# Attention stage: bulk loads issued from ScalarE, softmax sums inverted on VectorE without a trip through memory, and three of five low halves on GpSimd

## The chip, the cores and the metric

The kernel runs on one core of one Trainium2 chip. The time is device microseconds of one execution, the median of several runs; the profile is that of one further execution, with a time of its own.

## The reference

One encoder layer over two sequences of 1024 and 512 tokens (1536 together), width 1024, all in float32. An input projection feeds an mLSTM branch and an attention branch; gates merge them and an output projection and a norm end the layer. Only the attention branch matters here. It has 16 query heads of size 64 and 4 key and value heads, each shared by 4 query heads:

```python
def attend(qb):
    sc = jnp.einsum('bqkgd,bskd->bkgqs', qb, ka) * scale
    pr = jax.nn.softmax(sc, axis=-1)
    return jnp.einsum('bkgqs,bskd->bqkgd', pr, va)
...
y_a = (att * jax.nn.silu(z_a.astype(f32))).astype(x.dtype) @ w_ao
```

## The kernel before

Four stages follow each other with a barrier between them: `project`, `attend`, `mlstm`, `finish`. The change lies in `attend`. Float32 products are made there from a high and a low half: TensorE multiplies high by high, low by high and high by low.

The attention is cut into chunks of 512 queries of one head, three to a head, and each chunk into pairs of key tiles (two tiles of 128 keys): 2 pairs for the chunk of the short sequence, which comes first in its head, and 4 for each of the other two. That makes 10 pairs to a head and 160 in all, and 48 chunks. Two heads form a slot of 20 pairs; there are 8 slots, and queries, keys, values and gate of a slot lie in buffers of which there are two.

Of each pair TensorE does three steps: "peak" (2 matmuls of keys against queries into the one buffer `top`, L1895), "scores" (4 matmuls, transposed, L1909 and L1911) and "values" (6 matmuls, L1926 to L1928). VectorE takes the maximum of `top` (L1841, L1844); the next "peak" waits for it. Maxima of a chunk are transposed, sent to memory ("send max", L1764) and fetched into one row of `q_high` ("fetch max", L1771), so that the scores come out with the maximum subtracted. ScalarE then makes the exponentials (L1868) and their high half (L1873), VectorE or GpSimd the low half `p_lo` (L1853, L1809). 64 columns of ones beside the values make rows 64 to 127 of the result the sums, all 64 alike. ScalarE copies the result out ("fold", L1878). The sums then travel: row 64 is sent to memory, fetched as 128 x 4 numbers, inverted on VectorE (L1859), sent back, and fetched as 64 equal rows (`spread`); GpSimd multiplies by the inverse ("normalise", L1816) and by the gate (L1821), and SP stores.

`attention_plan` gives every step a due time in ticks of one pair, and each engine runs its steps in the order of these times, whatever the real time. "Peak" runs `LEAD` = 6 pairs ahead of "scores", "values" 2.5 ticks behind. All loads and small transfers are issued by SP, in that one order: "load q and k" (5 transfers, 3456 KB) and "load v and gate" (3 transfers, 1536 KB) stand between the small ones.

Of the kernel before, what the change touches and what calls it, by code (L numbers as in the profile page):

```python
# [1630 lines left out]
POOL_PAIRS = tuple(t for t in range(NPAIR) if t % 5 in (1, 3))  # L1631
LEAD, VALUE_AT = 6, 2.5


def attention_plan():

    plan = {e: [] for e in ("sp", "pool", "act", "dve", "pe")}

    def at(engine, tick, kind, n):
        plan[engine].append((tick, kind, n))  # L1640

    for t, (hd, c, ci, first, i, count) in enumerate(attention_pairs()):
        at("pe", t - LEAD + 0.35, "peak", t)
        at("dve", t - LEAD + 0.8, "maximum", t)
        at("pe", t, "scores", t)
        at("act", t + 0.4, "exponent", t)
        at("act", t + 0.85, "high", t)
        at("pool" if t in POOL_PAIRS else "dve", t + 1.3, "low", t)
        at("pe", t + VALUE_AT, "values", t)
        if i == count - 1:  # L1650
            at("dve", t - LEAD + 0.9, "turn maximum", ci)
            at("sp", t - LEAD + 1.3, "send max", ci)
            at("sp", t - LEAD + 2.1, "fetch max", ci)
            done = t + VALUE_AT
# [12 lines left out]
    for steps in plan.values():  # L1667
        steps.sort(key=lambda step: step[0])
    return plan


def attend(nc, p_feat, stacks, v_stacks, g_att, peaks, sums):

    with Scope(nc, "t") as sc:
# [16 lines left out]
        tot, inv = (sc.sb(n, [P, 2, CH // P]) for n in ("tot", "inv"))  # L1691
# [7 lines left out]
        head_loaded, rest_loaded, low_loaded, v_loaded = (sc.sems(n, 2) for n in (  # L1699
            "head_loaded", "rest_loaded", "low_loaded", "v_loaded"))  # L1700
# [5 lines left out]
        sums_sent, sums_loaded = sc.sems("sums_sent", 2), sc.sems("sums_loaded", 2)  # L1706
        inv_made, inv_sent, inv_loaded = sc.sem("inv_made"), sc.sems("inv_sent", 2), sc.sems("inv_loaded", 2)
# [27 lines left out]
        with nc.Block() as block:  # L1735

            @block.sync
            def _(sp):
                for _, kind, n in plan["sp"]:
                    if kind == "load q and k":  # L1740
                        b, hd, kv = n % 2, HEADS_SLOT * n, HEADS_SLOT * n // GRP
                        if n >= 2:

                            sp.wait_ge(scored, CREDIT + SLOT_PAIRS * (n - 1))
                        sp.dma_start(k_high[b][:].bitcast(F32), stacks[HA + kv]).then_inc(head_loaded[b], 16)
                        sp.dma_start(q_full[b][:, 0, :].bitcast(F32), stacks[hd]).then_inc(head_loaded[b], 16)
                        sp.dma_start(k_low[b][0:DA, :].bitcast(F32), stacks[HA + KVA + kv, 0:DA, :]).then_inc(low_loaded[b], 16)
                        sp.dma_start(q_high[b][0:DA, :, :].bitcast(F32),
                                     stacks[hd:hd + 2, 0:DA, :].rearrange("n p t -> p n t")).then_inc(low_loaded[b], 16)
                        sp.dma_start(q_full[b][:, 1, :].bitcast(F32), stacks[hd + 1]).then_inc(rest_loaded[b], 16)  # L1750
                    elif kind == "load v and gate":
                        b, kv = n % 2, HEADS_SLOT * n // GRP
                        if n >= 2:

                            sp.wait_ge(gated, CREDIT + NCI // NSLOT * (n - 1))
                        for dst, cut in ((v_high, slice(0, DA)), (v_low, slice(DA, P))):
                            sp.dma_start(dst[b][:, :, 0:DA].bitcast(F32), v_stacks[:, kv, cut].rearrange("(t p) d -> p t d", p=P))\
                                .then_inc(v_loaded[b], 16)
                        row = R_ZA + HEADS_SLOT * DA * n
                        sp.dma_start(gate[b][:], p_feat[row:row + HEADS_SLOT * DA, :].rearrange("(n p) t -> p n t", p=DA))\  # L1760
                            .then_inc(v_loaded[b], 16)
                    elif kind == "send max":
# [11 lines left out]
                    elif kind == "send sums":  # L1774
                        sp.wait_ge(folded, CREDIT + n + 1)
                        sp.dma_start(sums[0, n:n + 1, :], num[n % NUMS][DA:DA + 1, :]).then_inc(sums_sent[n % 2], 16)
                    elif kind == "fetch sums":
                        sp.wait_ge(sums_sent[n % 2], landed(n))
                        sp.dma_start(tot[:, n % 2, :], sums[0, n].rearrange("(p j) -> p j", p=P)).then_inc(sums_loaded[n % 2], 16)
                    elif kind == "send inverse":  # L1780
                        sp.wait_ge(inv_made, CREDIT + n + 1)
                        sp.dma_start(sums[1, n].rearrange("(p j) -> p j", p=P), inv[:, n % 2, :]).then_inc(inv_sent[n % 2], 16)
                    elif kind == "fetch inverse":
                        sp.wait_ge(inv_sent[n % 2], landed(n))
                        if n >= 2:
                            sp.wait_ge(normed, CREDIT + n - 1)
                        sp.dma_start(spread[n % 2][:], sums[1, n:n + 1, :].to_broadcast([DA, CH])).then_inc(inv_loaded[n % 2], 16)
# [8 lines left out]
            def _(pool):  # L1796
# [7 lines left out]
                for _, kind, n in plan["pool"]:  # L1804
                    if kind == "low":

                        pool.wait_ge(gated, CREDIT + pool_steps_before("gate", kind, n))
                        pool.wait_ge(hi_made, CREDIT + n + 1)
                        nc.gpsimd.tensor_sub(p_lo[n % RINGW][:], prob[n % RINGP][:], p_hi[n % RINGW][:].bitcast(F32))\  # L1809
                            .then_inc(lo_pool, 1)  # L1810
                    elif kind == "normalise":
                        pool.wait_ge(lo_pool, CREDIT + pool_steps_before("low", kind, n))
                        pool.wait_ge(inv_loaded[n % 2], landed(n))
                        if n >= 2:
                            pool.wait_ge(stored[n % 2], landed(n - 2))
                        nc.gpsimd.tensor_mul(att[n % 2][:], num[n % NUMS][0:DA, :], spread[n % 2][:]).then_inc(normed, 1)  # L1816
                    elif kind == "gate":
                        hd, c = chunk_of[n]
                        pool.wait_ge(normed, CREDIT + n + 1)
                        pool.wait_ge(v_loaded[slot_of_head(hd)], CREDIT + 48 * (hd // (2 * HEADS_SLOT) + 1))  # L1820
                        nc.gpsimd.tensor_mul(att[n % 2][:], att[n % 2][:], gate[slot_of_head(hd)][:, hd % 2, chunk_cut(c)])\  # L1821
                            .then_inc(gated, 1)

            @block.vector
            def _(dve):
# [8 lines left out]
                for _, kind, n in plan["dve"]:  # L1834
# [20 lines left out]
                    elif kind == "invert":  # L1855
                        dve.wait_ge(sums_loaded[n % 2], landed(n))
                        if n >= 2:
                            dve.wait_ge(inv_sent[n % 2], landed(n - 2))
                        nc.vector.reciprocal(inv[:, n % 2, :], tot[:, n % 2, :]).then_inc(inv_made, 1)  # L1859

            @block.scalar
            def _(act):
                for _, kind, n in plan["act"]:
                    if kind == "exponent":
# [378 lines left out]
def encoder_layer(nc, x, w_in, b_if, norm_pre, q_gain, k_gain, w_mo, w_ao, w_out, norm_final, rope, y):  # L2243
# [10 lines left out]
    peaks, sums = scratch("peaks", NCI, P, BLOCK), scratch("sums", 2, NCI, CH)  # L2254
    attend(nc, p_feat, stacks, v_stacks, g_att, peaks, sums)
# [37 lines left out]
```

## Time and profile before

| | us |
|---|---|
| median of 3 runs | 2613.01 (2611.56 to 2614.57) |
| the profiled execution | 2623.4 |
| its span in the trace | 2621.6 |
| attention, first "peak" to last "fold" | 1271.5 to 1907.5 |

The page gives TensorE 2323.8 us busy (89% of the span), VectorE 1530.6, ScalarE 1192.4, GpSimd 1071.4. A busy share is a mean over four stages that are bound by different things; what counts for this change is what TensorE waits for inside the attention stage. Durations in rows are in us or ns as each view says; an idle time in brackets is that of the engine just before the instruction, with what ended it.

### The profile page before, as it was taken

To read this page: it belongs to the slowest core of one execution; us is meant where nothing else is said; L and a number is where in the kernel's file an instruction comes from. 1 tells how busy PE (TensorE), PEld (TensorE's weight loads), DVE (VectorE), ACT (ScalarE), POOL (GpSimd) and SP (SyncE) were. 2 spreads that over 40 slices of the span, in tenths; PEclk is the share of its full clock that TensorE was granted. 3 is DMA by queue.
4 is the path that set the end of the run, shared out by engine and by line. 5 is a ranking of instruction groups with operands and counts; after the bars stand their busy time and mean duration, and the time that the engine had idled before them with its cause. 6 is when DMAs were issued, how large, how long until landed. Compare 5 with 4: busy or idle time off the path is not lost. (4 is left out here: it accounts for less than half of the span.)

```text
span 2621.6 us, 35201 instructions
## 1 busy us (share of the span) xinstructions
PE 2323.8 (89%) x13621; PEld 2111.3 (81%) x13621; DVE 1530.6 (58%) x1766; ACT 1192.4 (45%) x1572; POOL 1071.4 (41%) x548
## 2 busy tenths in 40 slices
PE   5999999999999999999488677787949995999998
PEld 5999999999999999999366555565639884888887
DVE  6576776776666777765355455565648883113222
ACT  4235643455334553453165455565737873211121
POOL 2455555554445555554145344454610001533320
PEclk9999999999999999999698888898969997999999
DMA  3334444556343345442533443433144533753332
GB/s 122 115 129 145 136 146 164 166 210 216 128 157 127 114 142 176 154 156 103 157 82 64 98 100 75 101 71 80 27 130 140 161 123 117 246 181 129 121 134 83
DMA packets 242261, 342.46 MB, mean 131 GB/s; under 512 B 57760, under 2 KB 131328, under 8 KB 242096
## 3 DMA queue, kind: packets, MB, share of 16 engines
q1 hardware_dynamic: 216528, 286.20, 36.2%
q10 hardware_dynamic: 25568, 54.01, 5.4%
q8 instruction: 109, 1.79, 0.3%
q14 instruction: 56, 0.46, 0.1%
HBM read 232.81 MB, written 107.35 MB: 130 GB/s over the span
## 5 line engine op out<-in xcount | busy, mean ns | idle before, releaser
L601 POOL TENSOR_TENSOR a_w_lo<-a_raw,a_w_hi 128x1024 fp32r<-128x1024 f32 (+1 forms) x152 | 394.2, 2594 | 321.3 <-ACT a_w_hi L938 321.1
L1060 PE MATMUL a_acc<-a_w_hi,a_act_hi 128*128 128x256 f32 (+1 forms) x1512 | 435.8, 288 | 11.2 <-DVE a_stage L772 8.5
L1061 PE MATMUL a_acc<-a_w_lo,a_act_hi 128*128 128x256 f32 (+1 forms) x1512 | 431.3, 285 | 0.0
L1062 PE MATMUL a_acc<-a_w_hi,a_act_lo 128*128 128x256 f32 (+1 forms) x1512 | 431.1, 285 | 0.0
L1060 PE MATMUL a_acc<-a_act_hi,a_w_hi 128*128 128x384 f32 x1120 | 382.0, 341 | 16.5 <-DVE a_stage L772 12.2
L1062 PE MATMUL a_acc<-a_act_hi,a_w_lo 128*128 128x384 f32 x1120 | 376.1, 336 | 0.0
L1061 PE MATMUL a_acc<-a_act_lo,a_w_hi 128*128 128x384 f32 x1120 | 376.0, 336 | 0.0
L938 ACT ACTIVATE a_w_hi<-a_raw 128x1024 fp32r<-128x1024 f32 (+1 forms) x190 | 201.5, 1060 | 329.5 <-PE a_acc L1062 322.7
L1060 PEld LDWEIGHTS a_acc<-a_w_hi,a_act_hi 128*128 128x128 f32 x1512 | 292.7, 194 | 13.1 <-issue 9.5
L1061 PEld LDWEIGHTS a_acc<-a_w_lo,a_act_hi 128*128 128x128 f32 x1512 | 292.7, 194 | 0.0
L1062 PEld LDWEIGHTS a_acc<-a_w_hi,a_act_lo 128*128 128x128 f32 x1512 | 292.6, 194 | 0.0
L1868 ACT ACTIVATE t_prob<-t_scr 128x1024 f32<-128x1024 f32 x160 | 164.4, 1027 | 226.7 <-PE t_scr L1911 224.6
L1841 DVE TENSOR_REDUCE t_nmax<-t_top 128x1 f32<-128x1024 f32 x128 | 156.1, 1219 | 182.5 <-PE t_top L1895 182.4
L772 DVE TENSOR_TENSOR a_stage<-a_parts,a_acc 128x768 f32<-128x768 f32 (+2 forms) x152 | 144.1, 948 | 164.1 <-PE a_acc L1062 163.8
L1060 PEld LDWEIGHTS a_acc<-a_act_hi,a_w_hi 128*128 128x128 f32 x1120 | 211.4, 189 | 20.9 <-issue 16.0
L1909 PE MATMUL t_scr<-t_q_full,t_k_high 128*128 128x512 f32 x320 | 135.3, 423 | 99.1 <-DMA t_q_high<-peaks 98.9
L1061 PEld LDWEIGHTS a_acc<-a_act_lo,a_w_hi 128*128 128x128 f32 x1120 | 211.6, 189 | 0.0
L1062 PEld LDWEIGHTS a_acc<-a_act_hi,a_w_lo 128*128 128x128 f32 x1120 | 211.4, 189 | 0.0
L2122 POOL TENSOR_TENSOR f_w_lo<-f_raw,f_w_hi 128x512 fp32r<-128x512 f32 x48 | 63.2, 1346 | 355.6 <-ACT f_w_hi L2138 355.6
L601 POOL TENSOR_TENSOR a_w_lo<-a_rest,a_w_hi 128x1024 fp32r<-128x1024 f32 (+1 forms) x38 | 104.1, 2740 | 223.6 <-ACT a_w_hi L938 223.6
L1809 POOL TENSOR_TENSOR t_p_lo<-t_prob,t_p_hi 128x1024 fp32r<-128x1024 f32 x64 | 153.5, 2398 | 77.4 <-ACT t_p_hi L1873 73.8
L1816 POOL TENSOR_TENSOR t_att<-t_num,t_spread 64x512 f32<-64x512 f32 x48 | 61.8, 1288 | 277.7 <-issue 267.0
(226 smaller groups left out, 5430.0 us busy)
## 6 DMA issues: line engine op xcount, KB each, us to landing
a_raw<-w_in SPq DMA_DIRECT2D x56, 1024.0 KB, 5.4
p_feat<-a_stage ACTq DMA_DIRECT2D x40, 768.0 KB, 4.8
stacks<-a_guest SPq DMA_DIRECT2D x72, 256.0 KB, 2.5
a_raw<-w_in SPq DMA_DIRECT2D x32, 512.0 KB, 4.8
p_tok<-a_stage ACTq DMA_DIRECT2D x20, 768.0 KB, 3.7
t_q_full<-stacks SPq DMA_DIRECT2D x16, 768.0 KB, 11.1
m_raw<-p_feat SPq DMA_DIRECT2D x24, 512.0 KB, 4.0
f_stage<-p_feat SPq DMA_DIRECT2D x12, 1024.0 KB, 6.3
```

The lines of the kernel that those rows point to most:

```text
L601: nc.gpsimd.tensor_sub(slot_of(w_lo, r, b), weights_of(r, b), slot_of(w_hi, r, b).bitcast(F32))\
L772: ins = nc.vector.tensor_add(out, known[:, :, skip:], a[:, :, skip:])
L938: nc.scalar.activation(slot_of(w_hi, r, b), weights_of(r, b), ACT.Copy).then_inc(hi_made, 1)
L1060: nc.tensor.matmul(out, s_hi, m_hi, start=begin, stop=False)
L1061: nc.tensor.matmul(out, s_hi, m_lo, start=False, stop=False)
L1062: last = nc.tensor.matmul(out, s_lo, m_hi, start=False, stop=end)
L1809: nc.gpsimd.tensor_sub(p_lo[n % RINGW][:], prob[n % RINGP][:], p_hi[n % RINGW][:].bitcast(F32))\
L1816: nc.gpsimd.tensor_mul(att[n % 2][:], num[n % NUMS][0:DA, :], spread[n % 2][:]).then_inc(normed, 1)
L1841: nc.vector.tensor_reduce(out=nmax[:, ci % 2, i:i + 1], in_=top[:].rearrange("p a b -> p (a b)"), axis=AX.X, op=ALU.max, negate=True).then ...
L1868: nc.scalar.activation(prob[n % RINGP][:], scr[n % 2][:], ACT.Exp).then_inc(exp_made, 1)
L1909: nc.tensor.matmul(scr[n % 2][:, j, :], k_high[b][:, keys], q_full[b][:, hd % 2, chunk_cut(c)], start=True, stop=False)
L2122: nc.gpsimd.tensor_sub(w_lo[cut], raw[:, k % (KT // 2), :], w_hi[cut].bitcast(F32))\
```

## The change

The loads of queries, keys, values and gate go from SP's queue to ScalarE's; the key and query loads of a slot are cut in two each, so that the short sequence's columns come first (7 transfers instead of 5). The four transfers of a chunk's sums go away: VectorE inverts all 64 equal rows, 512 columns, from `num` straight into `spread`. GpSimd multiplies by the gate first and by the inverse second, and the store waits for the second. GpSimd makes the low half of pairs 0, 2 and 4 of five instead of 1 and 3. `LEAD` becomes 8.

```diff
-POOL_PAIRS = tuple(t for t in range(NPAIR) if t % 5 in (1, 3))
-LEAD, VALUE_AT = 6, 2.5
+POOL_PAIRS = tuple(t for t in range(NPAIR) if t % 5 in (0, 2, 4))
+LEAD, VALUE_AT = 8, 2.5
...
             at("act", done + 0.6, "fold", ci)
-            at("sp", done + 0.9, "send sums", ci)
-            at("sp", done + 1.7, "fetch sums", ci)
-            at("dve", done + 2.5, "invert", ci)
-            at("sp", done + 2.7, "send inverse", ci)
-            at("sp", done + 3.5, "fetch inverse", ci)
-            at("pool", done + 4.4, "normalise", ci)
-            at("pool", done + 4.5, "gate", ci)
-            at("sp", done + 5.5, "store", ci)
+            at("pool", done + 0.9, "gate", ci)
+            at("dve", done + 0.9, "invert", ci)
+            at("pool", done + 2.1, "normalise", ci)
+            at("sp", done + 3.0, "store", ci)
     for s in range(NSLOT):
-        at("sp", (s - 1) * SLOT_PAIRS + 0.5 if s else -2 * LEAD, "load q and k", s)
-        at("sp", (s - 1) * SLOT_PAIRS + VALUE_AT + 5.9 if s else -LEAD, "load v and gate", s)
+        at("act", (s - 1) * SLOT_PAIRS + 1.5 if s else -2 * LEAD, "load q and k", s)
+        at("act", (s - 1) * SLOT_PAIRS + VALUE_AT + 6.2 if s else -2 * LEAD, "load v and gate", s)
...
-                        sp.wait_ge(gated, CREDIT + n + 1)
+                        sp.wait_ge(normed, CREDIT + n + 1)
                         sp.dma_start(g_att[hd * DA:(hd + 1) * DA, chunk_cut(c)], att[n % 2][:]).then_inc(stored[n % 2], 16)
...
+                    elif kind == "gate":
+                        hd, c = chunk_of[n]
+                        pool.wait_ge(lo_pool, CREDIT + pool_steps_before("low", kind, n))
+                        pool.wait_ge(folded, CREDIT + n + 1)
...
+                        nc.gpsimd.tensor_mul(att[n % 2][:], num[n % NUMS][0:DA, :], gate[slot_of_head(hd)][:, hd % 2, chunk_cut(c)])\
+                            .then_inc(gated, 1)
                     elif kind == "normalise":
                         pool.wait_ge(lo_pool, CREDIT + pool_steps_before("low", kind, n))
...
+                        pool.wait_ge(inv_made, CREDIT + n + 1)
+                        nc.gpsimd.tensor_mul(att[n % 2][:], att[n % 2][:], spread[n % 2][:]).then_inc(normed, 1)
...
                     elif kind == "invert":
-                        dve.wait_ge(sums_loaded[n % 2], landed(n))
+                        dve.wait_ge(folded, CREDIT + n + 1)
                         if n >= 2:
-                            dve.wait_ge(inv_sent[n % 2], landed(n - 2))
-                        nc.vector.reciprocal(inv[:, n % 2, :], tot[:, n % 2, :]).then_inc(inv_made, 1)
+                            dve.wait_ge(normed, CREDIT + n - 1)
+                        nc.vector.reciprocal(spread[n % 2][:], num[n % NUMS][DA:P, :]).then_inc(inv_made, 1)
...
+                    if kind == "load q and k":
...
+                            act.wait_ge(scored, CREDIT + SLOT_PAIRS * (n - 1))
+                        for t, loaded in ((slice(SEQS[0], T), tail_loaded), (slice(0, SEQS[0]), head_loaded)):
+                            act.dma_start(k_high[b][:, t].bitcast(F32), stacks[HA + kv, :, t]).then_inc(loaded[b], 16)
+                            act.dma_start(q_full[b][:, 0, t].bitcast(F32), stacks[hd, :, t]).then_inc(loaded[b], 16)
...
+                    elif kind == "load v and gate":
...
+                            act.wait_ge(gated, CREDIT + NCI // NSLOT * (n - 1))
+                            act.wait_ge(valued, CREDIT + SLOT_PAIRS * (n - 1))
...
                         if n % SLOT_PAIRS == 0:
+                            pe.wait_ge(tail_loaded[b], CREDIT + 32 * (use + 1))
+                        if n % SLOT_PAIRS == 2:
                             pe.wait_ge(head_loaded[b], CREDIT + 32 * (use + 1))
```

## Rows read from the trace of the kernel before

**Rows 1.** Waits of PE by total, 1302 to 1907 us: total, times, longest.

```profile
PE t_scr L1909 <- DMA t_q_high<-peaks: 95.4, 21, 15.1
PE t_top L1895 <- DVE t_nmax L1841: 31.0, 9, 4.7
```

**Rows 2.** Timeline of PE: start, duration, instruction, idle before and its end.

```profile
1381.79 0.80 PE L1909 MATMUL t_scr<-t_q_full,t_k_high 128*128 128x512 f32 x1 [13.10 <-DMA t_q_high<-peaks]
...
1402.36 0.62 PE L1895 MATMUL t_top<-t_k_high,t_q_full 128*128 128x512 f32 x2
...
1405.08 0.62 PE L1895 MATMUL t_top<-t_k_high,t_q_full 128*128 128x512 f32 x2
```

**Rows 3.** Timeline of SP's queue, 1355 to 1390 us: issue of transfers.

```profile
1365.16 0.43 SPq L1745 DMA_DIRECT2D t_k_high<-stacks  x1
...
1367.74 0.75 SPq L1750 DMA_DIRECT2D t_q_full<-stacks  x1
...
1369.12 0.65 SPq L1771 DMA_DIRECT2D t_q_high<-peaks  x1
```

**Rows 4.** A stretch behind these issues: busy us, PEclk, DMA share, GB/s.

```profile
1369.20:1382.00 12.80, 0.21 (x1) 0.21 (x2) 0.00 (x0) 0.12 (x1) 0.00 (x0) 0.66 0.95 250
```

**Rows 5.** Reciprocals on DVE by line: duration ns min/median/max.

```profile
L1859 DVE RECIPROCAL t_inv<-t_tot x48: 134/177/180, 1316.6 to 1912.7; 128x4 f32<-128x4 f32 x48
...
L1479 DVE RECIPROCAL m_inv<-m_inv x12: 203/203/204, 1973.4 to 2187.2; 128x8 f32<-128x8 f32 x12
...
L881 DVE RECIPROCAL a_rope_stat<-a_rope_stat x12: 262/266/272, 167.7 to 1132.3; 128x20 f32<-128x20 f32 x12
```

**Rows 6.** Groups by line and shape, 1260 to 1925 us: busy, mean ns.

```profile
L1868 ACT ACTIVATE t_prob<-t_scr 128x1024 f32<-128x1024 f32 x160 | 164.4, 1027 | 226.7 <-PE t_scr L1911 224.6
L1841 DVE TENSOR_REDUCE t_nmax<-t_top 128x1 f32<-128x1024 f32 x128 | 156.1, 1219 | 182.5 <-PE t_top L1895 182.4
L1809 POOL TENSOR_TENSOR t_p_lo<-t_prob,t_p_hi 128x1024 fp32r<-128x1024 f32 x64 | 153.5, 2398 | 77.4 <-ACT t_p_hi L1873 73.8
...
L1816 POOL TENSOR_TENSOR t_att<-t_num,t_spread 64x512 f32<-64x512 f32 x48 | 61.8, 1288 | 277.7 <-issue 267.0 <-DMA t_spread<-sums 10.6
...
L1850 DVE STREAM_TRANSPOSE t_nmax_t<-t_nmax 128x32 f32<-128x32 f32 x48 | 10.1, 211 | 1.7
```

**Rows 7.** Timeline of POOL (first row) and of DVE.

```profile
1739.83 2.39 POOL L1809 TENSOR_TENSOR t_p_lo<-t_prob,t_p_hi 128x1024 fp32r<-128x1024 f32 x1
...
1741.02 2.28 DVE L1853 TENSOR_TENSOR t_p_lo<-t_prob,t_p_hi 128x1024 fp32r<-128x1024 f32 x1 [0.46 <-ACT t_p_hi L1873]
...
1747.03 1.23 DVE L1853 TENSOR_TENSOR t_p_lo<-t_prob,t_p_hi 128x1024 fp32r<-128x1024 f32 x1 [0.46 <-ACT t_p_hi L1873]
```

**Rows 8.** Timeline of ACT and its queue, 395 to 402 us.

```profile
396.37 1.05 ACT L938 ACTIVATE a_w_hi<-a_raw 128x1024 fp32r<-128x1024 f32 x1
396.43 0.43 ACTq L970 DMA_DIRECT2D p_feat<-a_stage  x1
```

**Rows 9.** Timeline of PE at two stalls outside attention.

```profile
478.47 0.41 PE L1060 MATMUL a_acc<-a_act_hi,a_w_hi 128*128 128x384 f32 x1 [1.63 <-DVE a_stage L772]
...
607.34 0.41 PE L1060 MATMUL a_acc<-a_act_hi,a_w_hi 128*128 128x384 f32 x1 [2.08 <-DVE a_stage L772]
```

**Rows 10.** The 6 us behind three stalls: busy us by engine, PEclk, DMA.

```profile
478.40:484.40 6.00, 5.93 (x34) 5.96 (x35) 6.00 (x4) 2.81 (x3) 4.50 (x3) 1.00 0.52 170
...
607.30:613.30 6.00, 5.96 (x25) 5.99 (x26) 4.14 (x2) 1.72 (x2) 5.92 (x4) 0.72 0.15 14
...
1381.80:1387.80 6.00, 6.00 (x16) 4.78 (x17) 2.97 (x2) 2.08 (x2) 4.55 (x3) 0.58 0.11 25
```

**Rows 11.** Timeline: PE's start of the second chunk, last fold, last store.

```profile
1302.45 0.80 PE L1909 MATMUL t_scr<-t_q_full,t_k_high 128*128 128x512 f32 x1 [8.04 <-DMA t_q_high<-peaks]
...
1906.87 0.60 ACT L1878 ACTIVATE t_num<-t_out 128x512 f32<-128x512 f32 x1 [6.41 <-PE t_out L1928]
...
1920.58 0.47 SPq L1791 DMA_DIRECT2D g_att<-t_att  x1
```

More of the change, by code:

```diff
@@ L1669, in attention_plan, with attend @@
     return plan
-def attend(nc, p_feat, stacks, v_stacks, g_att, peaks, sums):
+def attend(nc, p_feat, stacks, v_stacks, g_att, peaks):
     with Scope(nc, "t") as sc:
@@ L1690, in attend @@
         att = [sc.sb(f"att{b}", [DA, CH]) for b in range(2)]
-        tot, inv = (sc.sb(n, [P, 2, CH // P]) for n in ("tot", "inv"))
         nmax, nmax_t = (sc.sb(n, [P, 2, BLOCK]) for n in ("nmax", "nmax_t"))
@@ L1698, in attend @@
             "k_zeroed", "k_edged", "q_edged", "v_edged", "max_zeroed"))
-        head_loaded, rest_loaded, low_loaded, v_loaded = (sc.sems(n, 2) for n in (
-            "head_loaded", "rest_loaded", "low_loaded", "v_loaded"))
+        tail_loaded, head_loaded, rest_loaded, low_loaded, v_loaded = (sc.sems(n, 2) for n in (
+            "tail_loaded", "head_loaded", "rest_loaded", "low_loaded", "v_loaded"))
         peaked, max_made, max_turned = (sc.sem(n) for n in ("peaked", "max_made", "max_turned"))
@@ L1705, in attend @@
         valued, folded = sc.sem("valued"), sc.sem("folded")
-        sums_sent, sums_loaded = sc.sems("sums_sent", 2), sc.sems("sums_loaded", 2)
-        inv_made, inv_sent, inv_loaded = sc.sem("inv_made"), sc.sems("inv_sent", 2), sc.sems("inv_loaded", 2)
+        inv_made = sc.sem("inv_made")
         normed, gated, stored = sc.sem("normed"), sc.sem("gated"), sc.sems("stored", 2)
@@ L1739, in _ @@
                 for _, kind, n in plan["sp"]:
[L1740 to L1762, printed above, removed]
+                    if kind == "send max":
                         sp.wait_ge(max_turned, CREDIT + n + 1)
@@ L1773, in _ @@
                             .then_inc(max_loaded[n % 2], 16)
[L1774 to L1787, printed above, removed]
                     elif kind == "store":
                         hd, c = chunk_of[n]
-                        sp.wait_ge(gated, CREDIT + n + 1)
+                        sp.wait_ge(normed, CREDIT + n + 1)
                         sp.dma_start(g_att[hd * DA:(hd + 1) * DA, chunk_cut(c)], att[n % 2][:]).then_inc(stored[n % 2], 16)
@@ L1807, in _ @@
                         pool.wait_ge(gated, CREDIT + pool_steps_before("gate", kind, n))
+                        pool.wait_ge(normed, CREDIT + pool_steps_before("normalise", kind, n))
                         pool.wait_ge(hi_made, CREDIT + n + 1)
@@ L1810, in _ @@
                             .then_inc(lo_pool, 1)
+                    elif kind == "gate":
+                        hd, c = chunk_of[n]
+                        pool.wait_ge(lo_pool, CREDIT + pool_steps_before("low", kind, n))
+                        pool.wait_ge(folded, CREDIT + n + 1)
+                        pool.wait_ge(v_loaded[slot_of_head(hd)], CREDIT + 48 * (hd // (2 * HEADS_SLOT) + 1))
+                        if n >= 2:
+                            pool.wait_ge(stored[n % 2], landed(n - 2))
+                        nc.gpsimd.tensor_mul(att[n % 2][:], num[n % NUMS][0:DA, :], gate[slot_of_head(hd)][:, hd % 2, chunk_cut(c)])\
+                            .then_inc(gated, 1)
                     elif kind == "normalise":
                         pool.wait_ge(lo_pool, CREDIT + pool_steps_before("low", kind, n))
[L1813 to L1822, printed above, removed]
+                        pool.wait_ge(gated, CREDIT + pool_steps_before("gate", kind, n))
+                        pool.wait_ge(inv_made, CREDIT + n + 1)
+                        nc.gpsimd.tensor_mul(att[n % 2][:], att[n % 2][:], spread[n % 2][:]).then_inc(normed, 1)
             @block.vector
@@ L1863, in _ @@
                 for _, kind, n in plan["act"]:
-                    if kind == "exponent":
+                    if kind == "load q and k":
+                        b, hd, kv = n % 2, HEADS_SLOT * n, HEADS_SLOT * n // GRP
+                        if n >= 2:
+                            act.wait_ge(scored, CREDIT + SLOT_PAIRS * (n - 1))
+                        for t, loaded in ((slice(SEQS[0], T), tail_loaded), (slice(0, SEQS[0]), head_loaded)):
+                            act.dma_start(k_high[b][:, t].bitcast(F32), stacks[HA + kv, :, t]).then_inc(loaded[b], 16)
+                            act.dma_start(q_full[b][:, 0, t].bitcast(F32), stacks[hd, :, t]).then_inc(loaded[b], 16)
+                        act.dma_start(k_low[b][0:DA, :].bitcast(F32), stacks[HA + KVA + kv, 0:DA, :]).then_inc(low_loaded[b], 16)
+                        act.dma_start(q_high[b][0:DA, :, :].bitcast(F32),
+                                      stacks[hd:hd + 2, 0:DA, :].rearrange("n p t -> p n t")).then_inc(low_loaded[b], 16)
+                        act.dma_start(q_full[b][:, 1, :].bitcast(F32), stacks[hd + 1]).then_inc(rest_loaded[b], 16)
+                    elif kind == "load v and gate":
+                        b, kv = n % 2, HEADS_SLOT * n // GRP
+                        if n >= 2:
+                            act.wait_ge(gated, CREDIT + NCI // NSLOT * (n - 1))
+                            act.wait_ge(valued, CREDIT + SLOT_PAIRS * (n - 1))
+                        for dst, cut in ((v_high, slice(0, DA)), (v_low, slice(DA, P))):
+                            act.dma_start(dst[b][:, :, 0:DA].bitcast(F32), v_stacks[:, kv, cut].rearrange("(t p) d -> p t d", p=P))\
+                                .then_inc(v_loaded[b], 16)
+                        row = R_ZA + HEADS_SLOT * DA * n
+                        act.dma_start(gate[b][:], p_feat[row:row + HEADS_SLOT * DA, :].rearrange("(n p) t -> p n t", p=DA))\
+                            .then_inc(v_loaded[b], 16)
+                    elif kind == "exponent":
                         act.wait_ge(scored, CREDIT + n + 1)
@@ L2253, in encoder_layer @@
     project(nc, x, w_in, norm_pre, b_if, rope, q_gain, k_gain, p_feat, p_tok, stacks, v_stacks, neg_max, columns, bounce, blocks)
-    peaks, sums = scratch("peaks", NCI, P, BLOCK), scratch("sums", 2, NCI, CH)
-    attend(nc, p_feat, stacks, v_stacks, g_att, peaks, sums)
+    peaks = scratch("peaks", NCI, P, BLOCK)
+    attend(nc, p_feat, stacks, v_stacks, g_att, peaks)
     mlstm(nc, p_feat, p_tok, neg_max, columns, g_mem)
```

## The prediction

> **What bounds the kernel now.** I read the page first. TensorE is busy for most of the span, but the chain that ended last reaches back only into the final stage, so what matters for this change must come from the attention stage alone. There I asked for TensorE's waits. From 1302 us, where the second chunk's scores begin, to the last values, two waits make up nearly all the idle time: 95.4 us for the fetched maxima and 31.0 us for VectorE's maximum [rows 1]. The timeline shows where they lie. In the flow one "peak" follows the other by 1405.08 - 1402.36 = 2.72 us, 12 matmuls of 0.227 us with no idle time [rows 2]. Once in every slot the flow breaks: SP issues the five loads of queries and keys from 1365.16 to 1368.49 and the next "fetch max" at 1369.12 [rows 3], and TensorE starts again at 1381.79 after 13.10 us of idling [rows 2]. In that gap the DMA engines are 95% busy at 250 GB/s [rows 4]: the small fetch stands behind the bulk loads in one queue. The 31.0 us are the same thing at second hand. They fall where values and gate are loaded, when the fetch of the sums is late, VectorE's "invert" waits for it, and the next maximum stands behind "invert".
>
> From 1302.45 to 1906.87, where the last fold begins [rows 11], are 604.4 us. The 158 pairs left by then would take 158 x 2.72 = 429.8 us in the flow. So 174.6 us are lost: 126.4 in the two waits, and the rest in short ones and in the clock, since after a long stall the granted clock was 0.58 over 6 us [rows 10], that is 84% of the time at 1.2 instead of 2.4 GHz, or 2.5 us lost.
>
> **The change part by part.** *Loads on ScalarE's queue.* The small transfers no longer stand behind the loads in a queue, and two more pairs of lead give them 5.4 us more. I take the 126.4 us and the clock loss as gone. No row shows bulk loads on one queue beside small transfers on the other; the bounds are nothing left and the full old wait less the lead, 13.1 - 5.4 = 7.7 us in each of seven slots (54 us), and I take nothing, since 5.4 us of lead come on top of a pipeline in which the fetch was barely late elsewhere. The Trainium skill speaks against me: "DMA: Bandwidth & Descriptors", section "Issuing engines are not separate DMA queues", says that transfers from any issuing engine run on the same 16 DMA engines and that a second issuer saves only issue time. By that sentence alone the 54 us would stay; the same page's section "Queues, rings and completion order" has each engine take turns between queues, by which they would go. No run here shows which.
>
> What ScalarE pays: five issues took 3.33 us on SP [rows 3], seven take about 2 x 0.43 more with gaps, 4.1 us. An issue can run while ScalarE's engine works (0.43 us from 396.43, inside an instruction from 396.37 to 397.42 [rows 8]), so 1.03 us of it hide under the exponential just ahead [rows 6]. Some 3.0 us remain. Behind them stand the high half and the fold; the low half on VectorE waits for the one and "invert" for the other, the next maximum stands behind both, and TensorE's "peak" waits for that. The stall grows past 5 us, long enough for the clock: I add 1.5 of the 2.5 us above, as the next stall swallows some. 7 x 4.5 = 32 us (bounds 0 and 7 x 6.6 = 46). The loads of values and gate come where VectorE is behind ScalarE anyway: nothing, and about 3 us a slot without that cover.
>
> *The inverse.* This is the large cost. VectorE's reciprocal took 177 ns for 4 columns, 203 for 8, 266 for 20 [rows 5]. From 8 to 20 that is 5.25 ns a column, from 4 to 8 6.5. For 512 columns: 266 + 492 x 5.25 = 2849 ns, or 3464 at 6.5. The low bound is one column at the rate of the maximum, 1219 / 1024 = 1.19 ns [rows 6], 0.61 us. I take 2.87 us, since three widths agree on the slope. It is paid 48 times, in VectorE's order.
>
> Whether it reaches TensorE follows from one buffer. "Peak" is done 0.62 us after it starts [rows 2], the maximum takes 1.22, and the next "peak" waits for it. In the flow the maximum ends 0.88 us before the next "peak" is due, so VectorE can fit in about 2.72 + 0.88 - 1.22 - 0.1 (the hop) = 2.3 us between two maxima before "peak" is late. Now lay out ten pairs in the plan's new order. After pair 1 VectorE does a transposition (0.21 [rows 6]), a low half (1.14 once the neighbouring instructions overlap; the row says 1.23 [rows 7]) and an "invert": 4.2 us, 1.9 too much, and 0.3 for the low half's input: 2.2. After pair 3 the same with its input ready: 1.9. After pair 7 a transposition and an "invert", 3.1, plus 0.9 in which "invert" waits for the fold (the values come 1.8 us behind "peak"): 1.7. So 5.8 us per head; 15 heads, 87 us; the last head has hardly any maxima left.
>
> The clock after these: a stall of 1.63 us left it at 1.00 for the next 6 us, one of 2.08 us brought it to 0.72, or 1.7 us lost [rows 9, 10]. With stalls of 1.7 to 2.2 us I take one full loss per head of the three, less what the next stall hides: 1.0 us x 16 = 16 us (bounds 0 and 48 x 1.7 = 82).
>
> *Three of five low halves on GpSimd.* Per head 6 x 2.40 + 6 x 1.29 = 22.1 us [rows 6] in 33 us: not the bound, and each low half is ready before its values. A low half on VectorE lasts 2.28 instead of 1.23 us when GpSimd is in one (1739.83 to 1742.22, [rows 7]); in the layout this strikes about once a head behind pair 8, where there is room. Nothing; without that room it would cost the 1.05 us. SP's four transfers a chunk go at no gain of their own: SP bounds nothing else.
>
> *Ends.* The first wait for the second chunk, 8.04 us [rows 11], is a fetch behind the values' load; two more "peaks" now come ahead of it. Between 0 and 8, I take 4 off. At the end the fold (done at 1907.47) was 13.1 us ahead of the last store's issue at 1920.58 [rows 11]. Now it is the inverse, one GpSimd multiplication and three hops: 2.87 + 1.29 + 0.3 = 4.5; 8.6 off.
>
> **The sum.** 429.8 + 87 + 32 + 16 = 564.8 against 604.4: 39.6 less. With 4 and 8.6: 52 us. From the profiled 2623.4 that is 2571; the median of the runs lies 10.4 lower, so 2561, and I say 2560.
>
> **Rivals.** *The reciprocal is cheap*, about 0.6 us: the 87 and the 16 vanish, 2457. Three widths speak against it.
> *The transfers still queue*: 54 us come back, 2614. The busy DMA engines [rows 4] speak for it, the added lead against it.
> *The clock falls at every inverse*: instead of 16 us 82, 2626, slower than before. It decides once a stall costs over (52 + 16) / 48 = 1.4 us of clock. The one row at 2.08 us speaks for it, that two of the three stalls are shorter against it.
> *The inverse shuts GpSimd out*, as the low half does: GpSimd would need 22.1 + 1.1 for gaps + 4 x 1.14 + 3 x 2.87 = 36.4 us a head against 33.0 and the clock's 1.0, 2.4 x 16 = 38 more, 2598. Only an instruction with two inputs shows it so far. On this the Trainium skill, "SBUF — State Buffer", section "Who interferes with whom", says that a VectorE instruction with at most one SBUF input, outside the two-port modes, does not contend with GpSimd; by it this rival would not occur.
>
> **Chances.** My forecast 0.60, with a range of its own from 2525 to 2600; cheap reciprocal 0.08; queueing 0.12; clock 0.12; GpSimd shut out 0.08. A difference under 0.2% (5 us) is about what a measurement of this kernel can't tell from none. The queueing case falls on all three sides by 0.04 each, and of the forecast's 0.60 I set 0.02 each aside for no change and slower, where its small terms all fall badly. Faster: 0.56 + 0.08 + 0.08 + 0.04 = 0.76; same 0.02 + 0.04 = 0.06; slower 0.02 + 0.04 + 0.12 = 0.18. The range, 2495 to 2625, leaves out the cheap reciprocal and most of the clock's case.
>
> **What would show it.** Right: 48 reciprocals of 64x512 near 2.87 us; waits of "peak" for VectorE's maximum near 120 us in place of 31; the wait for fetched maxima under 15 us; a stall of 5 us or more once a slot at the seven issues on ScalarE's queue. Wrong: reciprocals under 1 us, long waits for fetched maxima in the slots, or a granted clock in the stage well under 0.95 (the forecast leaves 2 x (16 + 7 x 1.5) = 53 us at half speed in 565).

## The result and the profile after

The changed kernel took 2587.24 us (median of its runs, 2586.41 to 2590.35) against 2613.01: ratio 0.9904, 95% interval 0.9882 to 0.9927. It is faster by 25.8 us, 1%, within the range given, but a little under half of the 53 us forecast. A second measurement of the same two kernels gave 0.9886 (below, first experiment).

The profiled execution took 2587.24 us as well. The head of its page:

```profile
span 2585.4 us, 35066 instructions
PE 2315.5 (90%) x13621; PEld 2109.0 (82%) x13621; DVE 1616.7 (63%) x1734; ACT 1189.8 (46%) x1572; POOL 1149.5 (44%) x580
```

VectorE has 86 us more work and is still busy for 63% only; what it costs TensorE isn't seen there. TensorE's waits show it, from the second chunk's scores at 1294.90 us to the last fold at 1879.22 (engine, waiting line, releaser: total, times, longest; line numbers differ from kernel to kernel, L1802 and L1805 are VectorE's two lines for the maximum here):

```profile
PE t_top L1882 <- DVE t_nmax L1805: 57.1, 15, 6.4
PE t_top L1882 <- DVE t_nmax L1802: 50.6, 31, 2.1
PE t_out L1913 <- POOL t_p_lo L1768: 5.4, 4, 2.1
```

Against [rows 1]: the wait for fetched maxima is gone from the list, and the wait of "peak" for VectorE's maximum has grown from 31.0 to 107.7 us. The same stretch as a window (length, then busy us and count of PE, PEld, DVE, ACT and POOL, granted clock, DMA share, GB/s):

```profile
1294.90:1879.20 584.30, 470.39 (x1893) 369.06 (x1891) 423.07 (x308) 353.45 (x365) 365.57 (x190) 0.94 0.32 74
```

The stretch fell from 604.4 us [rows 11] to 584.3. It began 7.6 us earlier (1294.90 for 1302.45). From the last fold to the next stage's first matmul, at 1900.22, are 21.0 us, where they were 29.3. Together that is 36.0 us, and the two spans differ by 36.2.

The operation that was in dispute, by its line (count: duration ns min/median/max, first and last start, shape):

```profile
L1820 DVE RECIPROCAL t_spread<-t_num x48: 3347/3348/3351, 1304.5 to 1879.8; 64x512 f32<-64x512 f32 x48
```

It takes 3.35 us. Two heads of TensorE's timeline, only "peaks" and not all of them; in brackets the idle time ahead:

```profile
1449.73 1.22 PE L1882 MATMUL t_top<-t_k_high,t_q_full 128*128 128x512 f32 x2 [5.92 <-DVE t_nmax L1805]
...
1458.55 0.73 PE L1882 MATMUL t_top<-t_k_high,t_q_full 128*128 128x512 f32 x2 [1.51 <-DVE t_nmax L1802]
...
1466.84 0.61 PE L1882 MATMUL t_top<-t_k_high,t_q_full 128*128 128x512 f32 x2
...
1471.44 0.74 PE L1882 MATMUL t_top<-t_k_high,t_q_full 128*128 128x512 f32 x2 [1.72 <-DVE t_nmax L1802]
1474.34 0.62 PE L1882 MATMUL t_top<-t_k_high,t_q_full 128*128 128x512 f32 x2
...
1485.15 0.73 PE L1882 MATMUL t_top<-t_k_high,t_q_full 128*128 128x512 f32 x2 [2.49 <-DVE t_nmax L1805]
...
1493.01 0.73 PE L1882 MATMUL t_top<-t_k_high,t_q_full 128*128 128x512 f32 x2 [2.12 <-DVE t_nmax L1802]
...
1507.54 0.74 PE L1882 MATMUL t_top<-t_k_high,t_q_full 128*128 128x512 f32 x2 [1.72 <-DVE t_nmax L1802]
```

Three stalls a head, one per inverse, as the plan's order gives them. In the first head, where a slot's loads are issued, the first stall is 5.92 us. Its cause is on ScalarE, on VectorE and on SP (timeline; ACTq and SPq are the engines' queues):

```profile
1438.41 1.03 ACT L1853 ACTIVATE t_prob<-t_scr 128x1024 f32<-128x1024 f32 x1 [0.60 <-PE t_scr L1898]
1438.42 0.34 ACTq L1831 DMA_DIRECT2D t_k_high<-stacks  x1
...
1441.42 1.38 ACTq L1836 DMA_DIRECT2D t_q_full<-stacks  x1
1442.90 1.06 ACT L1858 ACTIVATE t_p_hi<-t_prob 128x1024 fp32r<-128x1024 f32 x1 [3.46 <-PE t_out L1915]
```

```profile
1444.00 1.23 DVE L1814 TENSOR_TENSOR t_p_lo<-t_prob,t_p_hi 128x1024 fp32r<-128x1024 f32 x1 [3.66 <-ACT t_p_hi L1858]
1445.25 3.35 DVE L1820 RECIPROCAL t_spread<-t_num 64x512 f32<-64x512 f32 x1
1448.52 1.16 DVE L1805 TENSOR_REDUCE t_nmax<-t_top 128x2 f32<-128x1024 f32 x1
```

```profile
1440.36 0.32 SPq L1736 DMA_DIRECT2D peaks<-t_nmax_t  x1
1448.32 0.61 SPq L1743 DMA_DIRECT2D t_q_high<-peaks  x1
```

The first two of seven issues and part of the third run under the exponential, which ends at 1439.44; the rest hold ScalarE until 1442.90 (the view names a matmul as the releaser of those 3.46 us; the queue's rows show the issues). The low half, the inverse and the next maximum each start as the one before ends. The last pair of rows is a surprise: under the loads the send of the maxima took 8 us until "fetch max" could be issued, where the median send lands in 1.4. That is still a wait for bulk transfers, in another queue; the lead hides it from TensorE.

### The profile page after: what moved, and what is told of

Read it like the earlier page. It is cut to its first block and busy times, and to the rows that moved or that the text cites. A ratio compares the mean times of both kernels' runs of the same rounds, so it can differ in the third digit from the quotient of the medians.

```text
span 2585.4 us, 35066 instructions
## 1 busy us (share of the span) xinstructions
PE 2315.5 (90%) x13621; PEld 2109.0 (82%) x13621; DVE 1616.7 (63%) x1734; ACT 1189.8 (46%) x1572; POOL 1149.5 (44%) x580
## 3 DMA queue, kind: packets, MB, share of 16 engines
q1 hardware_dynamic: 167536, 238.71, 28.3%
## 5 line engine op out<-in xcount | busy, mean ns | idle before, releaser
L1768 POOL TENSOR_TENSOR t_p_lo<-t_prob,t_p_hi 128x1024 fp32r<-128x1024 f32 x96 | 234.7, 2445 | 155.8 <-ACT t_p_hi L1858 153.3
L1882 PE MATMUL t_top<-t_k_high,t_q_full 128*128 128x512 f32 x320 | 114.1, 440 | 134.3 <-DVE t_nmax L1805 63.7
L1802 DVE TENSOR_REDUCE t_nmax<-t_top 128x1 f32<-128x1024 f32 x128 | 154.4, 1207 | 91.9 <-PE t_top L1882 91.9
L1882 PEld LDWEIGHTS t_top<-t_k_high,t_q_full 128*128 128x128 f32 x320 | 60.3, 204 | 168.8 <-DVE t_nmax L1802 74.4
```

The costliest lines, as they stand in the source:

```text
L1802: nc.vector.tensor_reduce(out=nmax[:, ci % 2, i:i + 1], in_=top[:].rearrange("p a b -> p (a b)"), axis=AX.X, op=ALU.max, negate=True).then ...
L1882: ins = nc.tensor.matmul(top[:, half, :], q_full[b][:, hd % 2, q * P:(q + 1) * P], k_high[b][:, keys:keys + CH], start=True, stop=True)
```

## The experiments

The theory: the inverse in VectorE's order makes the stalls, the issues on ScalarE make them longer once a slot, and the transfers no longer matter. The rivals: the loads still compete with small transfers; the low halves on GpSimd or the lead decide; the inverse shuts GpSimd out. Ratios are to the kernel before in the same set of runs. The sets' medians of before differ (2623.27 for e1 to e4, 2613.86 for a0, e5, e6 and e10, 2612.88 for the others but b0), so between sets ratios are compared; one thousandth is 2.6 us.

**Both kernels again.** a0 is the changed kernel, b0 the one before.

> The changed kernel itself, beside the kernel before on the chip of this set. Theory (part of the 36 us between the two profiled executions is a difference between chips): 22 to 30 us faster than before, a ratio of 0.989 to 0.992. Rival (the timed runs of before were the odd ones): 34 us faster or more, under 0.987.

> The kernel before once more, for a second trace of it. The first profiled execution took 2623.4 us, 10.4 more than the median of the runs timed with it; the two traces of the changed kernel lie within 2 us of their medians. Theory (that one execution was slow where transfers are waited for, so that the forecast's base held some 10 us that no edit removes): about 2613 us, with some 10 us less in the attention stage's waits behind the loads or in the clock there, and the same everywhere else. Rival (profiling adds 10 us to this kernel): 2622 us or more again, with the same waits.

a0: 2584.9 us, 29.0 us under before, ratio 0.9886 (0.9871 to 0.9900), at the edge of what was expected. b0: 1.0002 (0.9990 to 1.0013). The second trace of before has the same stretch (waits, then window):

```profile
PE t_scr L1909 <- DMA t_q_high<-peaks: 90.8, 14, 14.4
PE t_top L1895 <- DVE t_nmax L1841: 30.7, 9, 5.0
PE t_out L1926 <- POOL t_p_lo L1809: 6.1, 7, 2.3
```

```profile
1301.48:1896.90 595.42, 475.37 (x1896) 371.11 (x1896) 335.43 (x340) 354.50 (x364) 284.73 (x155) 0.90 0.34 77
```

It takes 595.4 us, not 604.4, and its other stages last as long as before. So the 10.4 us by which the first profiled execution stood above the median lay almost wholly in the stage that the prediction worked out. Against b0 the changed kernel's gain is 595.4 - 584.3 = 11.1 us in the flow, 1301.48 - 1294.90 = 6.6 at the start and 28.3 - 21.0 = 7.3 at the end: 25.0, where the medians differ by 25.8.

**Is it the inverse?** e1 puts a copy in its place, e10 inverts 8 of the 512 columns.

```diff
e1: -  nc.vector.reciprocal(spread[n % 2][:], num[n % NUMS][DA:P, :])
    +  nc.vector.tensor_copy(spread[n % 2][:], num[n % NUMS][DA:P, :])
e10:+  nc.vector.reciprocal(spread[n % 2][:, 0:8], num[n % NUMS][DA:P, 0:8])
```

> The changed kernel with a plain copy of the 64 rows of sums into the inverse's place, so that the attention is not divided by its sums. Theory (the inverse's 3.35 us in VectorE's order takes back most of the gain): the waits of peak for the maximum fall from 121 us to under 50 (start-up and the issues on ScalarE's queue stay), the clock stays up, and the kernel is 90 to 115 us faster than with the inverse, 2470 to 2500. Rival (the loads on ScalarE's queue take it back): under 40 us faster, above 2545.

> The changed kernel with the inverse of 8 columns only in place of 512 (the other columns of the divisor stay at one, so most of the attention is not divided by its sums). Theory (the length of the inverse between two maxima is the cost): an instruction of 0.2 us fits the 2.3 us that VectorE has, peak waits for the maximum only at the start and at the loads' issue, under 50 us in all, and the kernel is 85 to 115 us faster than the changed one. Rival (the wait for the fold, not the length, holds VectorE): under 50 us faster, with waits of a microsecond left at every chunk.

e1: 2517.12 us, ratio 0.9608 (0.9585 to 0.9630), 73 to 77 us below the changed kernel, short of the theory's 90. The copy isn't a clean stand-in:

```profile
L1820 DVE COPY t_spread<-t_num x48: 422/1404/2624, 1305.8 to 1809.1; 64x512 f32<-64x512 f32 x48
```

The 422 ns are those of copies that began with GpSimd idle. The others began inside a GpSimd instruction and ended some 0.3 us behind its end: one ran from 1331.23 to 1332.63 us, GpSimd's from 1330.56 to 1332.35. The reciprocal never left 3347 to 3351 ns, though GpSimd was in an instruction during part of every one of the 48. And GpSimd's low half took 2.34 to 2.41 us beside an inverse, as it did without one, but 3.05 to 3.21 beside VectorE's low half, which has two inputs. The Trainium skill, "SBUF — State Buffer", section "Who interferes with whom", says that a copy can enter a mode in which VectorE and GpSimd lock each other out, and that an instruction with at most one SBUF input outside such modes does not contend; the copy and the reciprocal of this kernel agree with it. For the prediction it settles a rival: the inverse doesn't shut GpSimd out, nor GpSimd the inverse.

e10: 2500.57 us, 0.9564 (0.9548 to 0.9580), 84.3 us below a0 on the same chip. The inverse costs that much, just under the theory's span; the forecast had 87 + 16 = 103. Its waits (1294 to 1794 us) and its window:

```profile
PE t_top L1884 <- DVE t_nmax L1807: 18.3, 7, 2.8
PE t_top L1884 <- DVE t_nmax L1804: 14.7, 17, 1.6
PE t_scr L1898 <- DMA t_q_high<-peaks: 8.6, 6, 3.2
PE t_out L1915 <- POOL t_p_lo L1768: 4.8, 4, 2.1
```

```profile
1294.60:1793.70 499.10, 452.21 (x1893) 356.60 (x1891) 303.54 (x308) 352.74 (x366) 377.64 (x190) 0.98 0.38 86
```

Seven waits of 2.6 us are the slots' seven issues. Of the 17 that make 14.7 us, 14 stand behind the three issues of values and gate, some 2 us a slot: the prediction had them at nothing while VectorE is late anyway and at about 3 us without that cover. The waits for fetched maxima and low halves, 13.4 us, weren't in the forecast, by which the stretch without the inverse would be 429.8 + 32 = 462 us. In the changed kernel the inverse's stalls stand in the place of most of this: there TensorE waits for no fetched maximum, and the stall behind the issues of values and gate is 1.72 us, as it is in a head without them.

**Is it the loads?** e2 leaves out the loads of slots 2 to 7. e8 issues the ten transfers of a slot one to a pair.

```diff
e2: +  if n >= 2 and kind in ("load q and k", "load v and gate"):
    +      continue
e8: -  at("act", (s - 1) * SLOT_PAIRS + 1.5 if s else -2 * LEAD, "load q and k", s)
    -  at("act", (s - 1) * SLOT_PAIRS + VALUE_AT + 6.2 if s else -2 * LEAD, "load v and gate", s)
    +  for i in range(10):
    +      at("act", (s - 1) * SLOT_PAIRS + 1.5 + i if s else -2 * LEAD, "load", (s, i))
```

> The changed kernel without the bulk loads of slots 2 to 7: those slots compute with what slots 0 and 1 loaded, so the result is not the reference's. Theory: only the issue on ScalarE goes, once in each of six slots, 3.4 us and some 1.5 us of clock: 25 to 35 us faster, 2552 to 2562. Rival (loads in flight cost more than their issue, by crowding out the small transfers): 60 us faster or more, under 2530.

> The changed kernel with the ten load issues of a slot spread over ten ticks, one behind each exponential, in place of seven and three in a row. Theory (the issues hide under an exponential one at a time): the stall of 5.9 us once a slot falls to the 2.5 us of the other heads, 20 to 35 us faster than the changed kernel. Rival (the transfers, not the issues, hold ScalarE or the small fetches): within 8 us.

e2: 0.9780 (0.9762 to 0.9798), 28 to 32 us under the changed kernel; e8: 2562.62 us, 0.9811 (0.9795 to 0.9828), 20 to 24 under it. No stall in e8's stretch is longer than 2.5 us. By the ratios, spreading the issues gets back some three quarters of what leaving the loads out does; in the profiles the stretch is 557.1 us with all loads spread and 563.3 with those of six slots left out. So most of what the loads cost the changed kernel is the issues in a row on ScalarE, and little of it the bytes.

**The parts by themselves, in the kernel before.** e3 moves the loads to ScalarE's queue (with the changed kernel's cut in seven and due times) and leaves `LEAD` 6, the sums' trip and the low halves; e4 inverts in place and leaves the loads on SP.

```diff
e3: -  at("sp", (s - 1) * SLOT_PAIRS + 0.5 if s else -2 * LEAD, "load q and k", s)
    +  at("act", (s - 1) * SLOT_PAIRS + 1.5 if s else -2 * LEAD, "load q and k", s)
e4: -  at("dve", done + 2.5, "invert", ci)
    +  at("dve", done + 0.9, "invert", ci)
...
    +  nc.vector.reciprocal(spread[n % 2][:], num[n % NUMS][DA:P, :])
```

> The kernel before with the bulk loads alone moved to ScalarE's queue (in the changed kernel's pieces and at its due times); the sums still travel through memory, GpSimd makes two of five low halves, lead of 6 pairs. Theory: the waits for fetched maxima and for the sums behind the loads go, the issue on ScalarE stays, no inverse: 90 to 130 us faster than before, 2485 to 2525, and so faster than the whole change. Rival (small transfers still wait for the DMA engines that the loads fill): within 30 us of before.

> The kernel before with the inverse alone made in place from 64 rows of 512 columns (gate first, then inverse); loads stay on SP's queue, two of five low halves, lead of 6. Theory: the waits for fetched maxima stay at 80 us or more and the inverse adds its stalls, less the 31 us that waited for the sums: slower than before by 20 to 80 us, 2630 to 2690. Rival (the way through memory was what cost): 30 us faster than before or more.

e3: 2581.37 us, 0.9846 (0.9828 to 0.9864), 40 us faster than before, between the theory's 90 or more and the rival's 30 or less. e4: 2613.37 us, 0.9963 (0.9951 to 0.9975), 10 us faster, where the theory had it slower and the rival 30 us or more faster. Both expectations missed, and the loads alone do more than the whole change. Waits of e3, 1290 to 1880 us, the last one VectorE's, and then that wait of VectorE in the kernel before, 1302 to 1907 us:

```profile
PE t_scr L1913 <- DMA t_q_high<-peaks: 26.4, 21, 5.6
PE t_top L1899 <- DVE t_nmax L1819: 24.9, 9, 4.3
PE t_top L1899 <- DVE t_nmax L1822: 19.4, 6, 4.3
PE t_out L1930 <- POOL t_p_lo L1787: 18.3, 18, 2.8
DVE t_inv L1837 <- DMA t_tot<-sums: 110.0, 36, 9.2
```

```profile
DVE t_inv L1859 <- DMA t_tot<-sums: 59.0, 28, 5.9
```

With the loads moved the wait for fetched maxima falls from over 90 to 26 us. The late maxima don't go: they are 24.9 + 19.4 = 44.3 us where there were 31.0. VectorE's "invert" waits 110.0 us for the fetched sums, 51 more than before, and the next maximum stands behind it: one "invert" waited 5.47 us until 1553.67, and "peak" started at 1556.15 after 3.19 us of idling. All stalls of 2.5 us and more follow the issues of a slot's loads, as before. So the small transfers of the sums are late beside the loads in another queue too, and the late maxima that came from them go only with the trip itself. Waits of e4, 1290 to 1910 us:

```profile
PE t_scr L1893 <- DMA t_q_high<-peaks: 69.2, 7, 11.7
PE t_top L1879 <- DVE t_nmax L1825: 52.8, 24, 2.5
PE t_top L1879 <- DVE t_nmax L1828: 24.2, 15, 1.7
```

The queue's stall stays, and VectorE's is 77.0 us where the sums' trip had 31. Why it gains all the same its one profile doesn't settle: that execution was the slowest of its ten, 8.7 us above the median, and its span of 2620.3 us is no shorter than that of before.

**Low halves and lead.** e5 is the changed kernel with two low halves of five on GpSimd, e6 with `LEAD` 6.

```diff
e5: +POOL_PAIRS = tuple(t for t in range(NPAIR) if t % 5 in (1, 3))
e6: +LEAD, VALUE_AT = 6, 2.5
```

> The changed kernel with GpSimd making low halves 1 and 3 of five again, VectorE 0, 2 and 4. Theory (who makes the low halves hardly matters): within 10 us of the changed kernel, since VectorE has two more low halves a head but only one stands beside an inverse. Rival (the third low half on GpSimd is what makes the change pay): 20 us slower or more.

> The changed kernel with a lead of 6 pairs instead of 8. Theory (sending and fetching the maxima takes several us more while loads run on the other queue, and the longer lead hides that): waits for fetched maxima of 20 to 60 us come back and the kernel is 10 to 40 us slower than the changed one. Rival (the queue alone was the matter): within 5 us, waits under 10 us.

e5: 2581.15 us, 0.9869 (0.9854 to 0.9884), 3.8 us under a0 with intervals that overlap, as the theory had it: the third low half on GpSimd brings nothing. e6: 2593.87 us, 0.9916 (0.9901 to 0.9931), 9 us slower than a0, between theory and rival, and not by the wait that was expected: for fetched maxima TensorE waited 1.5 us in the stretch. So in the changed kernel it isn't the longer lead that took the old wait away. With the same lead e3 still waited 26.4 us for them; it keeps the sums' trip and lacks the inverse's stalls, and which of the two makes the difference no run shows by itself. Where the 9 us are its profile doesn't show: that execution was the fastest of its four, 5.7 us under the median, and its span is within 1 us of the changed kernel's.

**What would be better.** e7 inverts in two halves of 256 columns, each due in its own gap between two maxima; e9 is e7 and e8 together; e11 is the kernel before with e8's loads, `LEAD` 8 and the sums' trip kept, its steps due later.

```diff
e7: +  first_half, second_half = {9: (1.9, 3.9), 1: (2.9, 4.9), 5: (2.9, 3.9)}[t % 10]
    +  at("dve", done + first_half, "invert", (ci, 0))
    +  at("dve", done + second_half, "invert", (ci, 1))
e11:+  at("sp", done + 2.2, "fetch sums", ci)
    +  at("dve", done + 4.5, "invert", ci)
    +  at("sp", done + 6.0, "fetch inverse", ci)
    +  at("pool", done + 7.4, "normalise", ci)
```

> The changed kernel with each inverse cut into two of 256 columns, each due in a tick in which VectorE has no low half to make; the multiplication by the inverse and the store come later. Theory (what counts is the longest stretch between two maxima, not VectorE's sum): a half takes about 1.77 us (177 ns + 252 columns at (3348 - 177) / 508 = 6.24 ns) and fits the 2.3 us; the waits of peak fall from 107 us to 35 to 60, and the kernel is 45 to 80 us faster than the changed one. Rival (VectorE's sum, about 28 us a head with 12.2 for maxima, is the bound): under 25 us faster.

> The changed kernel with both edits: inverses in two halves in free ticks, load issues spread. Theory: the gains add, 70 to 110 us faster than the changed kernel, 2475 to 2515. Rival (one hides the other, the next bound is near): no faster than the better one of the two by over 10 us.

> The kernel before with loads on ScalarE's queue, their issues spread, a lead of 8, and the sums still sent through memory, but with the inverse and what follows due later (invert 4.5 ticks behind the values in place of 2.5), two of five low halves on GpSimd. Theory (the way through memory costs nothing once nobody waits for it in order): waits under 45 us in all, 2480 to 2525, about as fast as both edits of the in-place inverse. Rival (small transfers under load are too slow whatever the order): 2550 or more.

e7: 2517.37 us, 0.9635 (0.9621 to 0.9649), 66 to 70 us under the changed kernel, as the theory had it. e9: 2462.18 us, 0.9423 (0.9409 to 0.9437), 151 us under before and more than expected. e11: 2500.91 us, 0.9574 (0.9560 to 0.9588), within the time expected but not as fast as e9. Waits, reciprocals and window of e9:

```profile
PE t_top L1884 <- DVE t_nmax L1804: 4.8, 11, 0.6
PE t_out L1915 <- POOL t_p_lo L1770: 3.8, 3, 2.0
```

```profile
L1824 DVE RECIPROCAL t_spread<-t_num x96: 1689/1748/1750, 1306.4 to 1755.9; 64x256 f32<-64x256 f32 x96
```

```profile
1294.70:1753.60 458.90, 449.15 (x1893) 346.57 (x1891) 442.77 (x355) 355.18 (x366) 385.93 (x190) 1.00 0.36 94
```

VectorE does all 48 inversions, even more busy time than in the changed kernel (442.8 for 423.1 us), and almost nothing waits: half an inverse, 1.75 us, fits into the 2.3 us that the prediction found between two maxima, and the whole doesn't. The halves are both shorter and due in freer ticks; what a whole inverse in a freer tick would do wasn't tried. The granted clock of the stretch is 1.00. In e11, where the sums travel but nobody is due to use them so soon, TensorE's waits for maxima are 3.3 us in the stretch; its "values" wait 35.5 us for GpSimd's low halves, and it stays 39 us behind e9.

## Why the prediction came out half right

The direction held, and so did the mechanism of the inverse's stalls, the issues and the clock. Two steps of the sum failed; a third, on why the late maxima go, was right in its outcome and wrong in its reason. The forecast lay 27 us below the measured time: 10.4 by the first step and some 16 by the second.

**The base.** The prediction subtracted 10.4 us at the end because the profiled execution stood that far above the median. But it had already replaced that execution's stretch by a sum of its own, so what was long in it was no longer in the sum. b0 shows that some 9 us lay there. By the sum itself the changed kernel takes 2571 us, 42 under the median of before; the 10.4 us that made 52 of it were never to be had.

**"I take the 126.4 us and the clock loss as gone", and all else at 2.72 us a pair.** The forecast of the stretch was 564.8 us, measured are 584.3. Term by term:

- *Stalls of "peak"*: forecast as delays were 87 for the inverse and 7 x 3.0 = 21 for the issues, 108 us; listed as idle time are 107.7. But a listed wait is less than the delay. From 1466.84 to 1471.44 are 4.60 us, 1.88 more than the flow's 2.72, with 1.72 listed: 0.16 more, 46 times, or 115 us of delay for 108. And the pair behind the stall takes 1474.34 - 1471.44 = 2.90, 0.18 more (0.13 to 0.18 behind the other stalls that kept the clock), which the forecast didn't have at all: at most 8.3 us. Together 15.6.
- *The reciprocal* was mis-sized: 2.87 taken, 3.35 measured, within the bounds (at 512 columns the slope from 4 to 8 columns was the better one). That alone would be 45 x 0.48 = 21.6 us. The layout of the ten pairs was right: with 0.48 us more, the first two delays become 2.68 and 2.38, and 2.49 and 2.12 listed with 0.16 each are 2.65 and 2.28; the third, 2.18, came as 1.88. But in 9 of 15 heads the second stall lists only 0.57 to 1.51 us, and with the shorter third that took back all but 7 of the 21.6 us: that was luck.
- *The issues* came as forecast: ScalarE idled 3.46 us for 3.0 taken, and in six of the seven slots the stall was 5.4 to 6.4 us long, 3.5 more on average than the 2.49 of the other heads, 21 us in all. The loads of the seventh fall at the start of the stretch.
- *Low halves at nothing*: 5.4 us for GpSimd's and 0.8 for VectorE's, 6.2.
- *The clock*: 16 + 7 x 1.5 = 26.5 forecast. In the stretch's timeline 108 of 1896 matmuls start 0.42 to 0.51 us ahead of the next instead of 0.227, some 22 us. They come in 15 groups, one in each of the 15 heads, as the prediction had taken it.

Sum: 429.8 + 107.7 + 15.6 + 6.2 + 22 = 581, 3 short of the stretch. The start brought 7.6 us for 4, the end 8.3 for 8.6.

**Why the old waits go.** The prediction took both waits of [rows 1] as one thing, small transfers standing behind the loads in a queue, and let the new queue remove both. For the first, that holds in the main. e3 has the new queue and keeps 26.4 of the 95.4 us and, for the 31.0, has 44.3: beside the loads of another queue the sums still come late. In the changed kernel the late maxima of this kind are gone because the sums no longer travel: VectorE waits for no transfer in the stretch. Parts don't add either: 40 us for the loads and 10 for the inverse by themselves, 26 to 30 together, as the inverse in one piece gives back much of what the end of both waits gains; with the inverse cut in two and the issues spread, the change gains 151 us (e9).

**The rivals.** *Cheap reciprocal*: 3348 ns. *Transfers still queue*: no wait for fetched maxima is left, so the 54 us didn't come back. "DMA: Bandwidth & Descriptors" of the Trainium skill, section "Issuing engines are not separate DMA queues", has the transfers of all issuing engines run on the same 16 DMA engines, and a second issuer save only issue time. With the first this case agrees: the late sums of e3 and the send that took 8 us show that the bulk slows what runs beside it. With the second it doesn't: by the move of the loads alone the longest wait for a fetched maximum fell from 15.1 to 5.6 us, by more than the 3.33 us of issue. *GpSimd shut out*: fell, as above. *The clock falls at every inverse*: it doesn't, it falls at one of a head's three. Four of the stalls shown, and the 6 us behind each:

```profile
1449.70:1455.70 6.00, 5.97 (x19) 4.85 (x20) 4.17 (x4) 1.91 (x3) 1.88 (x2) 0.71 0.93 172
1471.40:1477.40 6.00, 5.96 (x26) 4.91 (x27) 3.77 (x3) 4.18 (x5) 3.32 (x3) 1.00 0.75 162
1485.10:1491.10 6.00, 5.74 (x24) 4.43 (x24) 5.12 (x4) 2.86 (x4) 3.08 (x3) 1.00 0.12 25
1493.00:1499.00 6.00, 5.99 (x19) 4.78 (x20) 2.11 (x2) 1.37 (x3) 3.56 (x2) 0.72 0.10 22
```

The clock stayed at 1.00 behind 1.72 and 2.49 us and was 0.72 behind 2.12, so the length of the stall ahead doesn't decide; [rows 10] had let me think that 2 us do.

## What to carry to other kernels

A second queue ends the wait in line, not the slowing by the bytes: what beside bulk loads must be fetched small and in order needs slack, as in e11, or has to go. When one stall is removed, what follows isn't the flow: look for what the stall had covered, and count each new stall with its refill, the slower pair behind it. An operation that runs beside the critical path is free only while it fits into the gap in its engine's order; cut to fit and placed in the gaps, the same inverse left TensorE almost no wait. And where an execution stands above the median, find out in which stage before carrying the difference over.

## What was new of the hardware

- VectorE's reciprocal went by its columns: 177 ns for 4 [rows 5], 1748 for 256, 3348 for 512, some 6.2 ns a column, with no stretch beside GpSimd; a copy of the same tile took 422 to 2624 ns.
- Seven DMA issues in a row on ScalarE's queue took 0.34 us for the first and 1.38 for the last, and left the engine 3.46 us without work.
- The send of maxima landed in 1.4 us at the median and took 8 under bulk loads that another engine had issued; in e3 VectorE waited 110.0 us for fetched sums beside such loads, in place of 59.0.
